# Between the output and the up projection: weight splits in other places, two filler products left out, another pair of banks

**Profiler page.** One profiled execution on the slowest core, in us unless ns is written; L12 is line 12 of the kernel. 1 busy time (PEld: TensorE's weight loads), 2 busy tenths in 40 slices (PEclk: granted clock), 3 DMA queues, 4 the chain that ended last, 5 costly groups with the idle time before them and its releaser, 6 DMA issues.

```text
span 1234.1 us, 23737 instructions
## 1 busy us (share of the span) xinstructions
PE 1212.3 (98%) x8954; PEld 1149.1 (93%) x8954; DVE 673.5 (55%) x956; ACT 602.7 (49%) x908; POOL 487.7 (40%) x224
## 2 busy tenths in 40 slices
PE   9899999999999999999999999999999999999997
PEld 9799999999989998999999999999999988888885
DVE  6774646554565348666666666666666643232224
ACT  7344444455655437544444444444444544444444
POOL 1233333333344433344444444444444444434443
PEclk9899999999999999999999999999999999999999
DMA  9545454544445563565665655665655565655551
GB/s 330 166 145 158 138 170 137 163 122 128 142 149 176 181 196 121 162 187 173 187 183 174 187 182 174 187 183 174 187 182 175 187 201 181 195 189 186 194 163 69
DMA packets 175695, 212.31 MB, mean 172 GB/s; under 512 B 6688, under 2 KB 162720, under 8 KB 175520
## 3 DMA queue, kind: packets, MB, share of 16 engines
q1 hardware_dynamic: 175216, 210.32, 55.1%
q10 hardware_dynamic: 432, 1.34, 0.3%
HBM read 209.53 MB, written 2.10 MB: 171 GB/s over the span
## 4 chain that ended last, share of the span: by engine, by line
PE 91%; DVE 5%; ACT 1%; SPq 1%; DMA 1%; issue 1%; DVEq 0%; ACTq 0%
PE psum L410 66%; PE psum L1754 19%; PE psum L1400 1%; DVE a_lo L1233 1%; DMA raw<-in_w_in 1%; DVE w_lo L394 1%; DVE a_lo L940 1%; PE psum L1565 1%; ACT w_hi L390 1%; PE psum L1455 1%; SPq L384 1%; PE psum L1782 0%; PE psum L1481 0%; PE psum L1583 0%; DVE xT L1249 0%
## 5 line engine op out<-in xcount | busy, mean ns | idle before, releaser
L394 POOL TENSOR_TENSOR w_lo<-raw,w_hi 128x1024 fp32r<-128x1024 f32 x192 | 473.0, 2463 | 723.6 <-ACT w_hi L390 723.6
L410 PE MATMUL psum<-a_hi,w_hi 128*128 128x258 f32 (+1 forms) x2360 | 676.1, 286 | 3.5 <-DVE w_lo L394 1.4
L410 PE MATMUL psum<-a_lo,w_hi 128*128 128x258 f32 (+1 forms) x2360 | 674.4, 286 | 0.0
L410 PE MATMUL psum<-a_hi,w_lo 128*128 128x258 f32 (+1 forms) x2360 | 670.7, 284 | 0.0
L390 ACT ACTIVATE w_hi<-raw 128x1024 fp32r<-128x1024 f32 x391 | 411.6, 1059 | 480.7 <-PE psum L410 347.6
L394 DVE TENSOR_TENSOR w_lo<-raw,w_hi 128x1024 fp32r<-128x1024 f32 x200 | 264.0, 1320 | 417.9 <-ACT w_hi L390 416.8
L410 PEld LDWEIGHTS psum<-a_hi,w_hi 128*128 128x128 f32 x2360 | 448.9, 190 | 9.9 <-issue 5.5
L410 PEld LDWEIGHTS psum<-a_lo,w_hi 128*128 128x128 f32 x2360 | 449.1, 190 | 0.0
L410 PEld LDWEIGHTS psum<-a_hi,w_lo 128*128 128x128 f32 x2360 | 446.8, 189 | 0.1
L1291 DVE SCALAR_TENSOR_TENSOR proj<-proj,par 128x256 f32<-128x256 f32 x88 | 112.9, 1283 | 40.6 <-ACT proj L806 40.6
L1754 PE MATMUL psum<-w_lo,a_hi 128*128 128x512 f32 x336 | 131.9, 393 | 0.0
(11 more groups left out here) (234 smaller groups left out, 629.5 us busy)
## 6 DMA issues: line engine op xcount, KB each, us to landing
raw<-in_w_up SPq DMA_DIRECT2D x176, 512.0 KB, 3.6
raw<-in_w_in SPq DMA_DIRECT2D x95, 512.0 KB, 4.0
raw<-in_w_down SPq DMA_DIRECT2D x88, 512.0 KB, 4.0
raw<-in_w_out SPq DMA_DIRECT2D x32, 512.0 KB, 3.7
xT<-in_features SPq DMA_DIRECT2D x3, 544.0 KB, 7.4
temp<-in_post_ffn_g ACTq DMA_DIRECT2D x1, 1024.0 KB, 7.9
out<-proj SPq DMA_DIRECT2D x2, 512.0 KB, 2.7
out<-proj SPq DMA_DIRECT2D x4, 256.0 KB, 2.8
```

Of the source, the lines that this page charges most:

```text
L394: eng.tensor_tensor(w_lo[:, j % SPLIT, :], raw[:, j, :], w_hi[:, j % SPLIT, :], ALU.subtract)\
L410: mm = pe.matmul(psum[:, bank + m, 0:t1 - t0], w[:, j % SPLIT, cols], a[:, k, t0:t1], start=(k == 0 and step == 0), stop=(k == KT - 1 and ...
```

**Timings so far.**

| what | before |
|---|---|
| median of three runs | 1235.96 us (1235.49 to 1236.74) |
| the profiled execution, its own time | 1235.84 us |
| its span in the trace | 1234.1 us |
| granted TensorE clock, mean | 0.995 |
| TensorE busy | 1212.3 us (98%) |
| VectorE, ScalarE, GpSimd busy | 673.5, 602.7, 487.7 us (55, 49, 40%) |
| the chain that ended last | PE 91%, DVE 5%, ACT 1% |

**Reference program.**

```python
def rmsnorm(x, g):
    return x * lax.rsqrt(jnp.mean(x * x, axis=-1, keepdims=True) + EPS) * g

def conv_ffn(h, w_up, conv_w, conv_b, w_down):
    u = h @ w_up                                   # 2048 -> 2 * 5632
    up = jnp.pad(u, ((0, 0), (CONV_W - 1, 0), (0, 0)))
    uc = conv_b + sum(conv_w[i] * up[:, i:i + L] for i in range(CONV_W))
    a, val = jnp.split(uc, 2, axis=-1)
    return (jax.nn.silu(a) * val) @ w_down         # 5632 -> 2048

y = jnp.concatenate([o_da, o_gla], axis=-1) @ w_out[l]   # 2048 -> 2048
h_res = h_res + rmsnorm(y, post_mix_g[l])
h = rmsnorm(h_res, pre_ffn_g[l])
h_res = h_res + rmsnorm(conv_ffn(h, ...), post_ffn_g[l])
```

**Modification.** In the last part of the output projection the low part of chunk 0 of the up weights keeps its place on VectorE, and that of chunk 2 moves behind the last evacuations of y. ScalarE makes the high part of chunk 3 right behind the last square of y, ahead of the root, instead of behind the first two tiles of `up_hi`. Two products of `busy` between the two token sums are left out (each shows as two records in the trace, four matmuls in all). The second group's second half goes to banks 6 and 7; for that TensorE waits until the row in bank 7 has been copied and the transposes in banks 6 and 7 have been read.

```diff
--- before.py
+++ after.py
@@ -358,6 +358,7 @@
             sem(n) for n in ("y_sums_full", "y_root_made", "y_rstd_made", "row_full"))
         y_scaled, x1_ready = sem("y_scaled"), sem("x1_ready")
         nat_full, nat_free, nat_squared = sem("nat_full"), sem("nat_free"), sem("nat_squared")
+        row_copied = sem("row_copied")
         halo_summed, halo_full, x1_ms_ready, x1_root_made, x1_rstd_made, x1_row_full = (
             sem(n) for n in ("halo_summed", "halo_full", "x1_ms_ready", "x1_root_made", "x1_rstd_made", "x1_row_full"))
         tap_done, conv_step, conv_done, silu_done, act_made = (
@@ -773,6 +774,7 @@
             act_e.activation(y_sq[:, 0, :], psum[:, 2, 0:NQ], ACT.Square).then_inc(y_squared, 1)
             act_e.wait_ge(chunk_used, OUT1)
             act_e.activation(y_sq[:, 1, :], psum[:, 3, 0:NQ], ACT.Square).then_inc(y_squared, 1)
+            split_hi(act_e, OUT1 // RAW, 3)
 
             act_e.wait_ge(eps_made, 1)
             act_e.wait_ge(y_sums_full, 1)
@@ -829,7 +831,6 @@
 
             up_hi(0)
             up_hi(1)
-            split_hi(act_e, OUT1 // RAW, 3)
             for k in range(2, 6):
                 up_hi(k)
             split_ahead_up(0, 0)
@@ -1219,7 +1220,7 @@
                 out_half(i, 0)
                 out_half(i, 1)
             out_half(N_OUT - 1, 0)
-            split_ahead_out(N_OUT - 1, 1)
+            split_lo(dve, OUT1 // RAW, 0)
             dve.wait_ge(y_summed, 1 + KT // 2)
             link(dve.tensor_tensor(y_acc[:, 0, :], y_acc[:, 0, :], y_acc[:, 1, :], ALU.add))
             dve.wait_ge(y_squared, KT - 1)
@@ -1227,6 +1228,7 @@
             evacuate_y(N_OUT - 1, 2)
             dve.wait_ge(y_squared, KT)
             evacuate_y(N_OUT - 1, 3)
+            split_lo(dve, OUT1 // RAW, 2)
 
             def up_lo(k):
                 dve.wait_ge(a_hi_ready, KT + k + 1)
@@ -1326,7 +1328,8 @@
             dve.reciprocal(x1_rstd[0:NM, 2:3], x1_rstd[0:NM, 2:3])
             dve.reciprocal(x1_rstd[:, 0:2], x1_rstd[:, 0:2]).then_inc(x1_rstd_made, 1)
             dve.wait_ge(x1_row_full, 1)
-            link(dve.tensor_copy(rb2[:], psum[:, NAT_BANK, 0:NQ]))
+            dve.tensor_copy(rb2[:], psum[:, NAT_BANK, 0:NQ]).then_inc(row_copied, 1)
+            dve.wait_ge(row_copied, 1)
             evacuate_up(0, 0, RAW - 1, u_sb_new=True)
             evacuate_up(0, 1, RAW)
             gate_up(0)
@@ -1334,7 +1337,7 @@
             evacuate_up(1, 0, 4, bank=Y2_BANK)
             split_ahead_up(1, 4)
             split_ahead_up(1, 6)
-            evacuate_up(1, 1, 8)
+            evacuate_up(1, 1, 8, bank=ROW_BANK)
             gate_up(1)
             with dve.Fori(2, N_UP - 1) as i:
                 up_iteration(i)
@@ -1679,7 +1682,6 @@
 
             pe.wait_ge(y_summed, 2 + KT // 2)
             token_sums(0, y_acc[:, 0, :])
-            busy(Y2_BANK, 2)
             pe.wait_ge(y_squared, KT)
             token_sums(1, y_sq[:, 1, :]).then_inc(y_sums_full, 1)
             busy(Y2_BANK, 3)
@@ -1730,7 +1732,10 @@
                 if j < 4:
                     project_chunk(pe, OUT1 // RAW + 1, j, Y2_BANK, 0, NQ)
                 else:
-                    up_chunk(1, j)
+                    if j == 4:
+                        pe.wait_ge(nat_free, 8)
+                        pe.wait_ge(row_copied, 1)
+                    project_chunk(pe, OUT1 // RAW + 1, j, ROW_BANK, 0, NQ)
                 if j == 0:
                     pe.matmul(psum[0:NM, NAT_BANK, SUMS:SUMS + 1], halo_ss[:], ones[:, 0:1], start=True, stop=True)\
                         .then_inc(halo_full, 1)
```

**After the run.**

| what | before | after |
|---|---|---|
| median of 17 runs each | 1236.07 us | 1233.78 us |
| span of the profiled execution | 1234.1 us | 1231.8 us |
| TensorE busy | 1212.3 us | 1211.6 us |

The account below looks back on a forecast made before the run. The prediction took TensorE, busy 98% of the span, as the bound, with only its waits able to give time back: 0.65 + 1.39 = 2.04 us off 1235.96 us gives 1233.9 us, range 1232.3 to 1235.5.

Parts of the forecast that it names:

- GpSimd's subtraction beside an a_lo operation costs TensorE its 1.39 us wait: Second TensorE wait, before the up projection's a_lo product: GpSimd's chunk 3 subtraction lengthens a_lo; moved earlier, 1.39 us goes.
- ScalarE's 1.04 us split between two a_hi tiles: Rival posed in the held-GpSimd experiment: the split delayed a_hi and thus a_lo; no wait, 1233.8 us; no chance given.
- The reciprocal comes 0.65 us earlier: First TensorE wait, the norm's row: reciprocal starts near 459.05 instead of 459.70, after VectorE's chunk 2 subtraction; 0.65 us.
- GpSimd then works from about 459 to 461.5: After the change, GpSimd's chunk 3 subtraction runs beside operations touching PSUM, so the 1.39 us wait goes.
- The later collisions keep their phase: Collisions after the second wait stay as they were, as both engines shift together; no separate term in the sum.
- The other banks free nothing: Second half's new banks: the awaited evacuations end at 505.6, before the chunk starts at about 506.0; 0 us.
- The strongest way to slower: GpSimd holds the reciprocal until about 461.5, another a_lo meets GpSimd for 2.1 us: about 1238.3 us; slower 0.07.

**Why the time fell by 2.3 us, and which terms of the forecast were too small.**

The main cause is that GpSimd's subtraction of chunk 3 (128x1024, 2.37 us) no longer runs beside the a_lo operations, with which VectorE makes the low parts of the up projection's activations. With nothing but ScalarE's high part of chunk 3 made earlier, so that GpSimd could start at 458.65 us instead of 464.24, the kernel before fell from 1236.13 us (its median in the runs beside) to 1234.54 us, and TensorE came 1.64 us earlier to the work behind the first up products. The other 0.79 us are the row of the norm, which needs the reciprocal and comes earlier with it. Together TensorE is 2.44 us ahead there, still 2.40 us at its next wait for a weight chunk, and the time fell by 2.3 us.

That the forecast of 1233.9 us came so near the measured 1233.78 us is in part luck. Its sum was short, and it started from a median of three runs, 1235.96 us, where 17 runs gave 1236.07. The interval of the measured ratio is 1.5 us wide, so the time alone can't tell the forecast gain of 2.04 us from 2.44 us; the traces can.

- *GpSimd's subtraction beside an a_lo operation costs TensorE its 1.39 us wait, and the earlier start removes it.* The mechanism was right, the size was short: the term is 1.65 us (12.68 - 11.03, with chunk 3's high part put back into the changed kernel). The forecast took the wait as the trace lists it. It lists idle time from the modelled end of the matmul before, but blocks of four matmuls that take 0.64 us on record follow each other in steps of 0.48 us. The block before the wait started at 464.91, so the next was due at 465.39 and started at 466.95: 1.56 us. The step behind the wait was 0.58 instead of 0.48 us, 0.10 more. With GpSimd's subtraction held back in the changed kernel the listed wait was 1.03 us and the cost 1.29 us, again 0.26 above the list.
- *It might instead be ScalarE's 1.04 us split between two a_hi tiles.* That was a rival to this term, and it is ruled out: with ScalarE's order left as changed and only GpSimd made to wait, the a_lo operation took 2.23 us instead of 0.48 and TensorE waited.
- *The reciprocal comes 0.65 us earlier.* It was 0.79 us (2.74 to 1.95 us behind the start of the last square). What sets it was named rightly, VectorE's own subtraction of chunk 2 in its new place. The forecast put the reciprocal at the end of that record, near 459.05; it is listed from 458.93, as VectorE's records overlap by some 0.08 us; the subtraction ended at 459.01 instead of 459.05, and the last square started 0.02 us later than before. The two parts that give this term don't add up: with the two fillers put back the reciprocal lost 0.09 us, with the subtraction put back ahead of the sums 0.33 us, together 0.42 of the 0.79. Taken alone, the moved subtraction thus gives 0.70 us and leaving out the fillers 0.46 us: they overlap in what they give. In the changed kernel the reciprocal waits for that subtraction (it ends at 459.01 us) and not for the root (it ends at 458.60 us), so that an earlier root gives little more.
- *GpSimd then works from about 459 to 461.5, beside operations that touch PSUM, and holds nothing.* It ran from 458.38 to 461.22, and nothing of VectorE's was long. It started beside VectorE's subtraction and took 2.84 us. With that subtraction back ahead of the sums it met none and took 2.35 us, so here GpSimd was the one that waited.
- *The later collisions keep their phase.* Right. The two later long a_lo operations took 2.03 and 2.59 us before and 2.04 and 2.60 us after, 2.4 us earlier. They cost TensorE next to nothing: it was busy for 13.99 of the 14 us from 472 to 486 us that hold both in the kernel before.
- *The other banks free nothing.* Right. With the second half back in banks 2 and 3, TensorE left its next wait 54.16 us behind the square, against 54.19 us.
- *The strongest way to slower, the reciprocal held by GpSimd until it is done.* It didn't come. (The forecast put it 1.6 us later, but from 459.70 to 461.5 us is 1.8 us, which makes its time about 1238.5 instead of 1238.3 us.) In the kernel before with chunk 3's high part early, the reciprocal at 459.99 us lies within GpSimd's run and takes 0.18 us, as in the kernel before. Nor are the products and sums with a PSUM operand held: beside GpSimd's run in the changed kernel they took 0.42 to 0.43 us, as before.

The sum of 2.04 us was thus 0.4 us short of the 2.44 us in the trace, 0.26 us of it in the wait and 0.14 us in the row.

What is held and what isn't goes with the operands, though no run here changed the operands alone: a_lo has xT and a_hi, both in SBUF, while the products with the row (`scale_y`) and the sums behind them (`add_x`) have one there and one in PSUM, and the reciprocal has one in all. The Trainium skill, "SBUF — State Buffer", section "Who interferes with whom", states that a VectorE instruction with two SBUF inputs contends with a GpSimd instruction that reads SBUF, that one with at most one SBUF input (outside the two-port modes) doesn't, and that issue order decides who blocks. The traces agree: 2.58 us and 2.23 us for a_lo where GpSimd was first, 0.18 us for the reciprocal, and 2.84 us for GpSimd where VectorE's subtraction was first.

**What to carry to other kernels.**

Where GpSimd and VectorE both have work with two SBUF operands, look for VectorE operations several times longer than their neighbours and ask what GpSimd does at that moment, and whether TensorE waits for them: of the three long a_lo operations of the kernel before only the first cost time. Starting GpSimd's piece some microseconds earlier, beside operations with a PSUM operand or a single one, gave about 1.65 of the 2.44 us here, for the move of one ScalarE instruction. Price a wait of TensorE by the start that was due (the step between matmuls), not by the idle time listed, and undo the parts of a change one at a time: two parts that shorten the same gap (0.09 and 0.33 us of 0.79) mustn't be added.

**What the runs showed of the hardware that was not expected.**

- A listed TensorE wait of 1.39 us cost 1.65 us, and one of 1.03 us cost 1.29 us: 0.26 us more each time, 0.17 us of it overlap of the matmul records and 0.10 us a slower step behind the wait.
- GpSimd's subtraction, 2.35 us when alone, took 2.84 us when it started 0.58 us behind the start of VectorE's subtraction, which kept its 1.21 us. In the other order VectorE's a_lo operation took 2.58 us instead of 0.48 and GpSimd kept its 2.37 us.
